# Attention output stored block by block, and read across the blocks by the merge

## What was changed

`attn_fm` keeps its size, but its column order becomes block by block: the 128 tokens of block r lie in columns 128 r to 128 r + 127. ScalarE's copy writes them in order. The merge's matmuls on the attention output read 512 tokens in the order of time through a view of three dimensions: 32 token groups i, and in each of them 16 columns d that lie 128 columns (256 bytes) apart.

```diff
         AT3 = attn_fm[:].rearrange("p (j t) -> p j t", j=2)
+        ATT = attn_fm[:].rearrange("p (j d i) -> p j i d", j=2, d=16)
...
-                e.activation(out=AT3.rearrange("p j (i d) -> p j d i", d=16)[:, :, r_, :],
+                e.activation(out=AT3[:, :, r_ * 128:(r_ + 1) * 128],
                              in_=bAT.rearrange("p (j i) -> p j i", j=2), func=AF.Copy).then_inc(sg["b_attn"], 1)
...
                     for kc in range(2):
-                        ins = e.matmul(bAD[:, :], lhsT=W[:, 24 + kc, cs], rhs=AT3[:, kc, tsl], start=kc == 0, stop=kc == 1)
+                        ins = e.matmul(bAD[:, :], lhsT=W[:, 24 + kc, cs], rhs=ATT[:, kc, tb * 32:(tb + 1) * 32, :], start=kc == 0, stop=kc == 1)
```

## The program it belongs to

```python
ATTN_GROUPS = ((128, 1), (512, 4), (2048, 16))     # (window, dilation)
for gi, (window, dilation) in enumerate(ATTN_GROUPS):
    o_g, lse_g = dilated_group_attention(q[:, :, sl], k[:, :, sl], v[:, :, sl], window, dilation)
    ...
alpha = softmax(stack(lses), axis=0)
attn = sum(alpha[..., None] * outs, axis=0).reshape(B, S, 256)
attn_d = attn @ w_attn_out
merged = gate[:, :, 0] * attn_d + gate[:, :, 1] * ssm_out
x = x + merged @ w_out
```

## The kernel as it stood

| what | value |
|---|---|
| time, median of 3 runs | 2233.55 us (2228.91 to 2299.17) |
| profiled execution: time, span of its slowest core | 2229.84 us, 2228.3 us |
| TensorE matmul busy | 2019.9 us, 91% of the span |
| VectorE busy | 977.6 us, 44% |
| ScalarE busy | 904.9 us, 41% |
| chain that ended last | TensorE 74%, VectorE 7%, issue 6%, DMA 5%, ScalarE 5% |

### Profiler output for the unedited kernel

How to read it: one execution, slowest core, us unless ns; L and a number is a source line. 1 busy time by engine, 2 the same in 40 slices (tenths; PEclk the granted TensorE clock), 3 DMA queues, 4 the chain that set the end, 5 groups by cost and what they waited for, 6 DMA issues and landing times.

```text
span 2228.3 us, 37295 instructions; the slowest of 8 cores (2214.2 to 2228.3 us)
## 1 busy us (share of the span) xinstructions
PE 2019.9 (91%) x11819; PEld 1069.2 (48%) x12040; DVE 977.6 (44%) x1698; ACT 904.9 (41%) x1751; POOL 307.8 (14%) x612
## 2 busy tenths in 40 slices
PE   3778878799996999877999998999999999999998
PEld 2545556544443666654444444444444444444443
DVE  4875557645554447754445422222222223232312
ACT  4656637625443554665225213232323232332311
POOL 1555523200000223332000020000000000000000
PEclk9998889799998999998999999999999999999999
DMA  6435447472335123655422596202020202020201
GB/s 174 123 89 147 120 127 192 117 160 97 114 123 128 73 58 93 168 116 112 135 68 84 114 200 132 76 23 92 20 95 20 95 20 95 11 103 10 82 5 57
DMA packets 81132, 215.51 MB, mean 97 GB/s; under 512 B 15408, under 2 KB 37168, under 8 KB 76720
## 3 DMA queue, kind: packets, MB, share of 16 engines
q1 hardware_dynamic: 73600, 166.45, 22.7%
q0 software_dynamic: 7344, 46.66, 12.7%
HBM read 205.48 MB, written 57.39 MB: 118 GB/s over the span
## 4 chain that ended last, share of the span: by engine, by line
PE 74%; DVE 7%; issue 6%; DMA 5%; ACT 5%; POOL 1%; SPq 1%; DVEq 0%; another core or an unknown queue 0%; ACTq 0%; POOLq 0%
PE bank L1614 14%; PE bank L1593 14%; PE bank L1598 14%; PE bank L1293 5%; PE bank L1298 5%; PE bank L795 4%; PE bank L1342 3%; PE bank L1319 2%; PE bank L1314 2%; PE bank L610 2%; PE bank L801 2%; DMA st<-att 2%; PE bank L1309 1%; DVE zz L711 1%; DMA att<-ob 1%
## 5 line engine op out<-in xcount | busy, mean ns | idle before, releaser
L1593 PE MATMUL bank<-h2fm,wgu 128*128 128x512 bf16 x1382 | 329.9, 379 | 2.5 <-DVE xres L1400 1.2
L1598 PE MATMUL bank<-h2fm,wgu 128*128 128x512 bf16 x1378 | 329.9, 379 | 1.6
L1571 DVE TENSOR_TENSOR actb<-silu,bank 128x512 bf16<-128x512 f32 x176 | 121.1, 688 | 426.1 <-PE bank L1598 411.9
L1614 PE MATMUL bank<-wd,actb 128*128 128x512 bf16 x1376 | 306.2, 381 | 1.7
L1533 ACT ACTIVATE silu<-bank 128x512 f32<-128x512 f32 x176 | 105.1, 597 | 406.9 <-PE bank L1593 405.5
L1593 PEld LDWEIGHTS bank<-h2fm,wgu 128*128 128x128 bf16 x1408 | 137.7, 98 | 167.5 <-issue 1.6
L1598 PEld LDWEIGHTS bank<-h2fm,wgu 128*128 128x128 bf16 x1408 | 137.7, 98 | 166.2
L1614 PEld LDWEIGHTS bank<-wd,actb 128*128 128x128 bf16 x1408 | 137.1, 98 | 161.1 <-issue 2.8
L940 ACT ACTIVATE prob<-bank,ob 128x256 bf16<-128x256 f32 (+1 forms) x384 | 140.2, 426 | 165.4 <-DVE ob L1027 118.3
L795 PE MATMUL bank<-wg,h_fm 128*128 128x512 bf16 x724 | 178.4, 389 | 4.2 <-issue 2.0
L1021 DVE TENSOR_REDUCE mx<-bank 128x2 f32<-128x256 f32 (+1 forms) x192 | 109.2, 569 | 95.5 <-PE bank L833 64.4
(11 more groups left out here) (192 smaller groups left out, 2874.4 us busy)
## 6 DMA issues: line engine op xcount, KB each, us to landing
xst<-x SPq DMA_DIRECT2D x32, 512.0 KB, 7.2
xres<-x SPq DMA_DIRECT2D x32, 512.0 KB, 5.3
x1buf<-xres SPq DMA_DIRECT2D x32, 512.0 KB, 3.5
xf<-x1buf SPq DMA_DIRECT2D x32, 512.0 KB, 4.6
xr<-x1buf SPq DMA_DIRECT2D x32, 512.0 KB, 3.6
out<-xr SPq DMA_DIRECT2D x32, 512.0 KB, 2.6
maty<-ssm_mats SPq DMA_DIRECT2D x16, 896.0 KB, 8.6
dpw<-wdp POOLq DMA_DIRECT2D x8, 1664.0 KB, 15.5
```

The costliest lines, as they stand in the source:

```text
L1571: e.tensor_tensor(out=AC3[:, c, :], in0=silu[m % 2][:], in1=banks[2 + m % 2][:, :], op=ALU.mult).then_inc(sg["f_act"], 1)
L1593: ins = e.matmul(banks[m % 2][:, :], lhsT=W[:, kc, cs], rhs=H2[:, kc, :], start=kc == 0, stop=kc == 7)
L1598: ins = e.matmul(banks[2 + m % 2][:, :], lhsT=W[:, 8 + kc, cs], rhs=H2[:, kc, :], start=kc == 0, stop=kc == 7)
L1614: ins = e.matmul(bF[k % 3][:, :], lhsT=AC3[:, c, i * 128:(i + 1) * 128], rhs=WDF[c][:, half * 512:(half + 1) * 512], start=c == 0, stop=c ...
```

## Expected

TensorE was taken to bound the merge, and a chain through several engines and transfers the attention-output blocks. The sum was 2233.6 - 8 (copies) + 26 (strided read), about 2252 us, 8 times in 10 between 2222 and 2276.

## Timing with the edit

Change in run time: +3.3%.

| | before | after |
|---|---|---|
| median time | 2232.72 us | 2306.65 us |
| ratio, 95% interval | | 1.0334 [1.031, 1.0357] |
| ScalarE copy of one block | 1262 ns | 385 ns |
| merge matmul on the attention output | 379 ns | 1028 ns |

The kernel became 3.3% slower, about 74 us; 2252 us had been forecast. The medians are over four executions of each kernel, one of which was in a slower state of the chip; the ratio (after over before) leaves those out.

A forecast was written before the change was run, and what follows sets the result against it.

The forecast's parts named there:

- Where the change acts: ScalarE copies hold 10.3 us of the chain, giving 8 us; in the TensorE-bound merge, longer matmuls lengthen the end equally.
- The copy in order: ScalarE's attention-output copy: each falls from 1262 ns to about 407 ns, and 32 copies give back 27 us of ScalarE.
- The price of the strided read: Merge's 128 matmuls on the attention output: 22.5 us more by weight loads, 27.6 at half column rate; 26 us taken.
- The worst case that was considered: Merge's matmuls on the attention output: a read at a third of the rate costs 55 us, giving 2281 us.

## Looking back

### Why the prediction was wrong

The main cause of the measured outcome is the rate at which TensorE takes in a moving operand whose columns lie 256 bytes apart: 1028 ns for a 512-column matmul instead of 379, four times the column time (0.86 us in place of 0.216). There are 128 such matmuls, in a stage that TensorE bounds, so 128 x 0.649 = 83 us by the durations in the trace. With this read alone, and the copy as before, the kernel took 2315.77 us against 2237.26, 78.5 us more; with the ordered copy alone it took 2226.65 us, 10.6 us less. Together that is 68 us, 3.0% of the time, against the 74 us, 3.3% (3.1 to 3.6 by the interval), of the change as a whole; the intervals overlap.

- **Where the change acts, right.** The prediction said that the copies matter little, because they are a small part of the chain, and that what the merge's matmuls gain in length the end gains. Of the 28 us that ScalarE saved, 10.6 us (7 to 14) reached the end; 8 us had been forecast. The second merge grew by 41.7 us, as the mean of the eight cores, and its 64 matmuls account for 41.5.
- **The copy in order, right.** 407 ns were expected by the nearest eviction of the same size; it took 385, down from 1262.
- **The price of the strided read, wrong; this is the step that failed.** The prediction had no row of such a read. It took weight loads whose tokens lie 16 columns (32 bytes) apart, 44 ns longer per 128 columns than loads in order, scaled that to 176 ns for 512 columns, took half the column rate (0.216 us more for each matmul) as the other guide, and put 26 us for 128 matmuls into the sum. The measured term is 649 ns for each, and some 80 us. A run in which the same matmul read its 512 columns in sixteen patterns shows why the stand-in failed: a moving operand with the same 32-byte step takes 1087 ns, 708 more than in order, four times what the loads suggested. Distance was not what was missed, since steps from 16 to 512 bytes all cost 1026 to 1087 ns; the moving operand pays far more for the step than a weight load shows. Why the two differ, no run shows.
- **The worst case that was considered, too mild.** A third of the rate was named, with 2281 us. A quarter of the rate was measured, and none of the sixteen patterns cost much more (1087 ns at the most).

The patterns also show what goes with the rate. Where four or more of the columns read one after another lie within 16 bytes, the matmul keeps its 379 ns (every second column 388, runs of four adjacent columns 378); with two in 16 bytes it takes 602 to 620 ns, about twice the column time; with one, 1026 to 1087 ns, four times. Three in 16 bytes were not tried.

The Trainium skill, in the page SBUF — State Buffer, section "Door 1: The DMA port swizzle", says that SBUF is read in lines of 16 bytes, that each access to a new line pays, that two accesses to a line suffice for full bandwidth, and that bf16 can be stepped by up to 8 elements for free. The trace agrees that 16 bytes is the distance at which the penalty is complete. It differs on the rest for a moving operand: two columns in 16 bytes take 602 to 620 ns against 379, and a step of 8 elements takes 1070 ns. By the measurement two are too few, and four are enough.

What stays open: the matmuls' durations give 83 us for the read, the stretches of the trace that hold the two merges 82, and the time of the run with the read alone 74 to 82; the small difference is not explained. Nor is it shown in which part of the kernel the ordered copy gains its 10.6 us.

### What to carry to other kernels

A layout change moves a stride from the engine that writes to the engine that reads, and the two pay on different paths: here 28 us came off ScalarE, which mostly had slack, and some 80 us went onto TensorE, which in the merge had almost none (busy for 240 of 248 us). Price the strided side on the engine and the operand that will carry it; a weight load is no stand-in for a moving operand. If a bf16 moving operand must be permuted, keep at least four adjacent columns together (378 ns at a 256-byte step between runs, against 1028 with single columns).

### What the runs showed of the hardware that was not expected

- For a moving operand the cost of stepping is complete at 16 bytes: 379, 388, 620 and 1070 ns at 2, 4, 8 and 16 bytes, and no more at 512 bytes (1028).
- Steps of 16, 32, 260 and 272 bytes are 4 to 6% slower (1070 to 1087 ns) than 64, 128, 256 and 512 bytes (1026 to 1028). No run explains it.
- Weight loads from a tile with 32 bytes between columns took 146 ns against 102 in order in the same stretch, an increase of 43%, where the moving operand with the same step goes from 379 to 1087 ns.
